# Decoder layer with a top-4-of-32 expert stage on one core: the end of the expert loop reordered, and its large weight transfers stopped two experts earlier

## The chip, the cores and the metric

The kernel runs on one core of a Trainium2 chip. The metric is device time in microseconds (us) of one execution, the median of several runs.

## The reference

One decoder layer over 256 tokens of width 1024 in float32: a hybrid mixer, cross-attention into 256 memory tokens, and a mixture of experts; at the end one RMSNorm. What matters here is the expert stage, which takes most of the time because all 32 experts' weights (12.6 MB each) are read from HBM:

```python
x = x + hybrid_mixer(rms_norm(x, norm_mix[l]), ...)
x = x + cross_attention(rms_norm(x, norm_xattn[l]), memn, w_q[l], w_kv[l], w_o[l])
xn = rms_norm(x, norm_moe[l]).reshape(B_ * S_, D_)
x = x + moe(xn, w_router[l], b_router[l], w_gate_up[l], b_gate_up[l], w_down[l], b_down[l])
...
# in moe: every token goes to its 4 best experts, weighted with a softmax over the 4 logits
hact = clamped_swiglu(xb @ w_gate_up[e] + b_gate_up[e])   # 1024 -> 2 x 1024
return hact @ w_down[e] + b_down[e]                       # 1024 -> 1024
...
return rms_norm(x, norm_final)
```

## The kernel before

The mixer and the attention take the first third of the time and are not touched. Then a loop called a round runs over the 32 experts. In a round each expert computes up to 64 of its tokens (SLOTS); there is one round here. All five engines run programs of their own, written out by hand, and wait for one another on semaphores. Nothing is scheduled by a planner.

**Weights.** An expert has eight chunks of gate/up weights and four chunks of down weights, each 128 x 2048 float32 (1 MB). SyncE (its queue is SPq in the profile) issues all the transfers, one behind the other. Buffers hold two chunks ("pairs": split0, split1, split2, set1 for gate/up, called LATE; set0, scores, raw01, raw23 for down, called FIRST) or, over the same memory, four chunks ("quads"). In the first experts transfers are pairs (2048 KB). From expert QUAD_FROM = 6 on they are quads (4096 KB), and from expert QUAD_UNTIL = 28 on pairs again. In the quad stage SyncE asks for the gate/up weights and then the down weights of the same expert. In the last stage it asks for the gate/up weights of expert e + 1 and then the down weights of expert e, which is the order in which TensorE uses them, so there the down weights lie one expert later in the queue. The last transfers are the down weights of expert 31: one pair and two single chunks, the second single with a semaphore last_chunk of its own.

**TensorE (PE).** The block of expert e is: `gates` (eight chunks; before chunk 2 `turn_weights`, two small transposes of routing weights; before chunks 4 and 6 `output`, which scatters the rows of expert e - 2 back to their tokens with two matmuls a time), then `select` (gathers the tokens of expert e + 1), then the four down chunks of expert e - 1 with `turn` (transposes the activations of expert e) between the second and the third. Each chunk is four steps of two matmuls side by side (L1348 and L1349; rows of `down` and of `gate_up` have these lines alike). `turn` is L1405, `turn_weights` L1386, `output` L1397, `select` L1371.

**The other engines.** ScalarE copies the gate/up result out of PSUM (L670, it releases `turn`), takes the sigmoid (L681), and copies the down result (L677 as y_rows; the last one, of expert 31, is L693 as y_last). VectorE adds biases and forms the activations h (L1059 to L1075), and adds scattered rows to the residual `res` (L1097, one instruction for each half t of the tokens).

**The end of the program.** Behind the gates of expert 31 TensorE does `turn` of expert 31, the down chunks of expert 30 with `turn_weights` in the middle, the down chunks of expert 31 (with a second `turn_weights`), and a final scatter of both experts, 30 and 31, into the same PSUM banks (L1493). For each half t it runs two matmuls for expert 30 (`wturned`, `y_rows`) and two for expert 31 (`wturned_last`, `y_last`), which accumulate. Then follow the two additions, the squares of the final norm on ScalarE (L698), its scaling on VectorE (L1153, L1154) and the stores of the two halves.

Of the kernel before, what the change touches and what calls it, by code (L numbers as in the profile page):

```python
# [17 lines left out]
TT = T // P  # L18
# [6 lines left out]
EXPERTS = 32  # L25
# [3 lines left out]
CHUNK = 2048  # L29
BANK = 512  # L30

SLOTS = 64
ROUNDS = T // SLOTS
GU_CHUNKS = KT
# [4 lines left out]
BLOCKS = EXPERTS + 1  # L39
GROUPS = P // EXPERTS  # L40
ABSENT = -3.0e38
OUT_BANK = (6, 2)
# [94 lines left out]
LATE = ("split0", "split1", "split2", "set1")  # L137
QUADS = ("late0", "late1", "first0", "first1")

QUAD_FROM, QUAD_UNTIL = 6, 28  # L140


def initial_slot(r, k):
# [10 lines left out]
def gate_quad(r, e, k):  # L154

    return QUADS[k // 4], r * (QUAD_UNTIL - QUAD_FROM) + e - (QUAD_FROM - 1)


def down_slot(r, i, half, j, late):

    return FIRST[2 * half + j // 2], r * (6 - half) + i + 2 - half - (11 if late else 0)


def down_quad(r, i, half):

    return QUADS[2 + half], r * 11 + i - (QUAD_FROM // 2 - 1)


def build(nc, x, mem, cols, consts, dense, bgu, b_router, w_router, norm_final, w_gate_up, w_down, b_down, out):
# [3 lines left out]
    with ctx:  # L173
# [84 lines left out]
        def carve(n):  # L258
# [26 lines left out]
            rstd_done router_scaled gmat_zero wone_zero gate_in gate_exp picked gmat_done bd_placed route_done  # L285
            onehot_ready sel_done x_ready gated_out turned
            gate_biased up_biased gate_ready up_ready lin_ready sig_ready h_ready
            last_chunk y_ready wone_ready wone_turned wturned_ready out_first out_done added fin_sq fin_root result
            written""".split()
        S = {n: sem(n) for n in names}  # L290
        in_x = [sem(f"in_x{t}") for t in range(TT)]
# [19 lines left out]
        def _(sp):  # L311
# [68 lines left out]
            with sp.Fori(0, n) as r:  # L380
                for kk in range(2):
                    used(r, 0, DN_CHUNKS + 2 * kk + 1)
                    load_down(0, 0, kk)

                def next_gate_up(e):
                    for kk in range(GU_CHUNKS // 2):
                        used(r, e, 2 * kk + 1)
                        load_gate_up(LATE[kk], e + 1, kk)

                def next_gate_up_quads(e):  # L390
                    for q in range(2):
                        used(r, e, 4 * q + 3)
                        load_gate_up_quad(e + 1, q)

                with sp.Fori(0, QUAD_FROM // 2 - 1) as i:
                    for half in range(2):
                        e = i * 2 + (1 + half)
                        next_gate_up(e)
                        for jj in range(DN_CHUNKS // 2):
                            used(r, e, GU_CHUNKS + 2 * jj + 1)  # L400
                            load_down(i + 1, half, jj)
                with sp.Fori(QUAD_FROM // 2 - 1, QUAD_UNTIL // 2 - 1) as i:
                    for half in range(2):
                        e = i * 2 + (1 + half)
                        next_gate_up_quads(e)
                        used(r, e, PER_EXPERT - 1)
                        load_down_quad(i + 1, half)
                next_gate_up(QUAD_UNTIL - 1)
                for e in range(QUAD_UNTIL, EXPERTS - 1):
                    next_gate_up(e)  # L410
                    for jj in range(DN_CHUNKS // 2):
                        load_down(e // 2, e % 2, jj)
                used(r, EXPERTS - 2, PER_EXPERT - 1)
                load_down(EXPERTS // 2 - 1, 1, 0)
                for i in range(2):
                    rows = half_of(down_rows(EXPERTS - 1), 1)
                    sp.dma_start(flat[FIRST[3]][:, i * CHUNK:(i + 1) * CHUNK], rows[:, i * CHUNK:(i + 1) * CHUNK])\
                        .then_inc(S["last_chunk"] if i else filled[FIRST[3]], 16)
                sp.dma_start(fin_g, norm_final).then_inc(S["in_fin"], 16)
                with sp.If(r + 1 < n):  # L420
                    for kk in range(2):
                        used(r, EXPERTS - 1, GU_CHUNKS + 2 * kk + 1)
                        load_gate_up(INITIAL[kk], 0, kk)
                    for kk in range(2):
                        used(r, EXPERTS, 2 * kk + 1)
                        load_down(0, 1, kk)
                    sp.wait_ge(S["added"], 2 * (r + 1) * BLOCKS + 2)
                    load_gate_up("early0", 0, INITIAL.index("early0"))
                    sp.wait_ge(S["in_fin"], (r + 1) * 16)
                    load_gate_up("early1", 0, INITIAL.index("early1"))  # L430
                    for kk in range(GU_CHUNKS // 2):
                        used(r, EXPERTS - 1, 2 * kk + 1)
                        load_gate_up(LATE[kk], 1, kk)
# [725 lines left out]
        def _(pe):  # L1159
# [181 lines left out]
            def chunk_ready(at, fills, i):  # L1341

                pe.wait_ge(filled[at], fills * 16)
                return flat[at][:, i * CHUNK:(i + 1) * CHUNK]
# [6 lines left out]
            def gate_up(w, k):  # L1351
                for b in range(2):
                    last = halves(b, x32[:, k, :], w[:, b * BANK:(b + 1) * BANK],
                                  w[:, D + b * BANK:D + (b + 1) * BANK], k == 0, k == KT - 1)
                last.then_inc(S["chunk_used"], 1)

            def down(w, j, h=h32, bank=4):
                for f in range(2):
                    k = 2 * j + f
                    last = halves(bank, h[:, k, :], w[:, f * D:f * D + BANK], w[:, f * D + BANK:(f + 1) * D], k == 0,  # L1360
                                  k == KT - 1)
                last.then_inc(S["chunk_used"], 1)
# [27 lines left out]
            def output(r, e, t):  # L1390

                if t == 0:
                    pe.wait_ge(S["wturned_ready"], r * BLOCKS + e)
                    pe.wait_ge(S["y_ready"], r * BLOCKS + e)
                for h in range(2):
                    mine = slice(h * SLOTS, (h + 1) * SLOTS)
                    last = nc.tensor.matmul(ps[:, OUT_BANK[t] + h, :], wturned[mine, t, :], y_rows[mine, :], start=True,  # L1397
                                            stop=True)
                last.then_inc(S["out_done"] if t else S["out_first"], 1)
# [15 lines left out]
            with pe.Fori(0, n) as r:  # L1415
# [3 lines left out]
                select(r, 1)  # L1419
                turn(r, 0)  # L1420

                def gates(r, e, quads=False, late=False):

                    input_ready(r, e)
                    for k in range(GU_CHUNKS):
                        if k == 2:
                            turn_weights(r, e)
                        if k == 4:
                            output(r, e, 0)
                        if k == 6:  # L1430
                            pe.wait_ge(S["up_biased"], r * EXPERTS + e)
                            output(r, e, 1)
                        gate_up(chunk_ready(*gate_quad(r, e, k), k % 4) if quads
                                else chunk_ready(*gate_slot(r, e, k, late), k % 2), k)

# [28 lines left out]
                    expert(r, i, 0, late=True)  # L1464
                    expert(r, i, 1, late=True)
                last_pair = EXPERTS // 2 - 1
                gates(r, EXPERTS - 1, late=True)
                pe.sem_inc(S["sel_done"], 1)
                pe.wait_ge(S["added"], 2 * (r * BLOCKS + EXPERTS - 1) + 2)
                turn(r, EXPERTS - 1)  # L1470
                pe.wait_ge(S["h_ready"], r * EXPERTS + EXPERTS - 1)
                down(down_chunk(r, last_pair, 0, 0, late=True), 0)
                down(down_chunk(r, last_pair, 0, 1, late=True), 1)
                turn_weights(r, EXPERTS)
                down(down_chunk(r, last_pair, 0, 2, late=True), 2)
# [2 lines left out]
                down(down_chunk(r, last_pair, 1, 0, late=True), 0, h32_last, 0)  # L1478
                turn_weights(r, EXPERTS + 1, 7)
                down(down_chunk(r, last_pair, 1, 1, late=True), 1, h32_last, 0)  # L1480
                down(down_chunk(r, last_pair, 1, 2, late=True), 2, h32_last, 0)
                pe.wait_ge(S["last_chunk"], r * 16 + 16)
                down(down_chunk(r, last_pair, 1, 3, late=True), 3, h32_last, 0)
                pe.wait_ge(S["wturned_ready"], r * BLOCKS + EXPERTS + 1)
                pe.wait_ge(S["y_ready"], r * BLOCKS + EXPERTS)
                pe.wait_ge(S["up_biased"], (r + 1) * EXPERTS)
                for t in range(TT):
                    for i, (w, y) in enumerate(((wturned, y_rows), (wturned_last, y_last))):
                        if i and t == 0:
                            pe.wait_ge(S["y_ready"], r * BLOCKS + EXPERTS + 1)  # L1490
                        for h in range(2):
                            mine = slice(h * SLOTS, (h + 1) * SLOTS)
                            last = nc.tensor.matmul(ps[:, OUT_BANK[t] + h, :], w[mine, t, :], y[mine, :], start=i == 0,  # L1493
                                                    stop=i == 1)
                    last.then_inc(S["out_done"] if t else S["out_first"], 2)
                with pe.If(r + 1 < n):
                    select(r + 1, 0)

# [64 lines left out]
```

## Time and profile before

| | |
|---|---|
| median of 3 runs | 1261.13 us (1261.08 to 1261.58) |
| profiled execution | 1260.81 us, of which the span from first to last instruction is 1259.0 us |
| TensorE busy | 1185.5 us (94%), with matmuls that are pipelined and whose ends are modelled |
| VectorE, ScalarE busy | 479.0 us (38%), 250.4 us (20%) |
| read from HBM | 459.76 MB |
| granted TensorE clock | mean 0.994 of full speed |

Times in a row are counted from the start of the span. A row of a timeline gives start, duration, engine, line, operation and, in brackets, how long the engine had been idle before it and what ended that. "Issue to landing" of a transfer is the time from SyncE's instruction to the last byte, so a long one means that transfers are queued ahead of it. Matmul durations overlap; the pace is read from their starts.

### The profile page before, as it was taken

The numbers are of one execution on the slowest core, as the hardware profiler recorded it, in microseconds if no ns is written. First come the engines' busy times: TensorE is split into PE (matmuls) and PEld (weight loads), VectorE is DVE, ScalarE is ACT, GpSimd is POOL, SyncE is SP. The second block draws the span as 40 slices with busy tenths as digits, with TensorE's granted clock in tenths as the row PEclk, the third lists the DMA queues.
The fourth block names the chain that finished last, engine by engine and source line by source line (L and its number), as shares of the span: only waits on it lengthen the run. The fifth ranks groups of instructions, "written<-read, shape, count | busy, mean of one in ns | idle before, by whom it ended". The sixth has DMA issues, their size and how long they took to land.

```text
span 1259.0 us, 18164 instructions
## 1 busy us (share of the span) xinstructions
PE 1185.5 (94%) x7504; PEld 612.3 (49%) x7504; DVE 479.0 (38%) x741; ACT 250.4 (20%) x353; POOL 5.6 (0%) x12
## 2 busy tenths in 40 slices
PE   8999999999899999999999998999899999999997
PEld 7999998998533333333333333333333333333332
DVE  6867867655422322222222232222222222232223
ACT  6339544544410100000010001000000010001002
POOL 0000100000000000000000000000000000000000
PEclk9999999999999999999999999999999999999999
DMA  8525646645879999999999999999999999999995
GB/s 328 197 101 201 246 165 268 243 159 201 366 312 428 429 426 433 433 432 433 432 430 431 431 431 433 430 431 432 433 433 433 433 432 430 431 426 426 429 426 246
DMA packets 27340, 461.46 MB, mean 367 GB/s; under 512 B 3217, under 2 KB 3361, under 8 KB 4513
## 3 DMA queue, kind: packets, MB, share of 16 engines
q1 hardware_dynamic: 26784, 460.16, 87.3%
q8 instruction: 35, 0.57, 0.2%
q0 software_dynamic: 224, 0.54, 0.1%
q10 hardware_dynamic: 288, 0.12, 0.0%
q14 instruction: 9, 0.07, 0.0%
HBM read 459.76 MB, written 1.05 MB: 366 GB/s over the span
## 4 chain that ended last, share of the span: by engine, by line
PE 62%; DMA 36%; ACT 1%; issue 1%; DVE 1%; SPq 0%; DVEq 0%; ACTq 0%
DMA late<-in_w_gate_up 36%; PE ps L1348 29%; PE ps L1213 5%; PE ps L1214 5%; PE ps L1215 5%; PE ps L1397 3%; PE ps L1234 2%; PE ps L1232 2%; PE ps L1233 2%; PE ps L1248 2%; PE ps L1371 1%; PE ps L1405 1%; PE ps L1179 1%; PE ps L1301 1%; PE ps L1281 1%
## 5 line engine op out<-in xcount | busy, mean ns | idle before, releaser
L1348 PE MATMUL ps<-late,s 128*64 128x512 f32 x1264 | 578.3, 601 | 55.1 <-DMA late<-in_w_gate_up 54.0
L1349 PE MATMUL ps<-late,s 128*64 128x512 f32 x1264 | 578.4, 601 | 0.0
L1348 PEld LDWEIGHTS ps<-late,s 128*64 128x64 f32 x1264 | 161.6, 137 | 410.3 <-issue 318.1
L1097 DVE TENSOR_TENSOR res<-res,ps 128x1024 f32<-128x1024 f32 x64 | 78.2, 1221 | 243.8 <-PE ps L1397 236.4
L1213 PE MATMUL ps<-act_hi,whi 128*128 128x256 f32 x576 | 163.9, 284 | 3.9 <-DVE act_lo L754 1.7
L1214 PE MATMUL ps<-act_lo,whi 128*128 128x256 f32 x576 | 163.0, 283 | 0.0
L1215 PE MATMUL ps<-act_hi,wlo 128*128 128x256 f32 x576 | 162.9, 283 | 0.0
L1349 PEld LDWEIGHTS ps<-late,s 128*64 128x64 f32 x1264 | 161.6, 137 | 0.0
L670 ACT ACTIVATE early<-ps 128x512 f32<-128x512 f32 x64 | 34.7, 594 | 555.0 <-PE ps L1349 555.0
L773 DVE TENSOR_TENSOR wlo<-raw,whi 128x2048 fp32r<-128x2048 f32 x47 | 107.4, 2290 | 51.9 <-ACT whi L503 51.8
L1348 PE MATMUL ps<-raw,s 128*64 128x512 f32 x256 | 116.7, 598 | 0.0
L1349 PE MATMUL ps<-raw,s 128*64 128x512 f32 x256 | 116.7, 598 | 0.0
L1213 PEld LDWEIGHTS ps<-act_hi,whi 128*128 128x128 f32 x576 | 110.5, 192 | 4.7 <-issue 4.6
L1214 PEld LDWEIGHTS ps<-act_lo,whi 128*128 128x128 f32 x576 | 110.5, 192 | 0.1
L1215 PEld LDWEIGHTS ps<-act_hi,wlo 128*128 128x128 f32 x576 | 110.5, 192 | 0.0
L503 ACT ACTIVATE whi<-raw 128x2048 fp32r<-128x2048 f32 x47 | 89.8, 1913 | 82.6 <-PE ps L1215 45.9
L1059 DVE TENSOR_TENSOR early<-ps,bgu_sb 128x512 f32<-128x512 f32 x64 | 41.2, 686 | 123.3 <-PE ps L1405 123.3
L1047 DVE TENSOR_TENSOR s<-ps,col 128x512 f32<-128x512 f32 x33 | 22.8, 692 | 131.3 <-PE ps L1371 128.9
L677 ACT ACTIVATE early<-ps 128x512 f32<-128x512 f32 x32 | 19.1, 597 | 267.1 <-PE ps L1349 267.1
L1397 PE MATMUL ps<-early 64*128 64x512 f32 x248 | 70.0, 641 | 0.0
L1348 PEld LDWEIGHTS ps<-raw,s 128*64 128x64 f32 x256 | 32.5, 136 | 58.8 <-issue 57.8
L1371 PEld LDWEIGHTS ps<-s 128*128 128x128 bf16 x1536 | 47.0, 98 | 26.7 <-issue 26.7
(195 smaller groups left out, 846.7 us busy)
## 6 DMA issues: line engine op xcount, KB each, us to landing
late<-in_w_gate_up SPq DMA_DIRECT2D x44, 4096.0 KB, 21.0
late<-in_w_gate_up SPq DMA_DIRECT2D x38, 2048.0 KB, 15.8
raw<-in_dense SPq DMA_DIRECT2D x51, 1024.0 KB, 4.8
late<-in_w_down SPq DMA_DIRECT2D x11, 4096.0 KB, 20.6
raw<-in_w_down SPq DMA_DIRECT2D x11, 4096.0 KB, 20.6
late<-in_w_down SPq DMA_DIRECT2D x10, 2048.0 KB, 16.3
raw<-in_w_down SPq DMA_DIRECT2D x9, 2048.0 KB, 19.2
early<-in_w_gate_up SPq DMA_DIRECT2D x2, 2048.0 KB, 9.2
```

The lines of the kernel that those rows point to most:

```text
L503: nc.scalar.activation(whi[m % SPL][:, :], raw[:, n % RAW, :], ACT.Copy)\
L670: nc.scalar.activation(gated[:, b * BANK:(b + 1) * BANK], ps[:, b, :], ACT.Copy)\
L773: V.tensor_tensor(wlo[m % SPL][:, :], raw[:, SPLIT_CHUNKS[m] % RAW, :], whi[m % SPL][:, :].bitcast(F32), ALU.subtract).then_inc(S["dense_l ...
L1059: V.tensor_tensor(dst, both_halves[:, :, n, :], b.broadcast_to([P, KT, SLOTS]), ALU.add).then_inc(S[name], 1)
L1097: V.tensor_tensor(res[:, t, :], res[:, t, :], ps[:, OUT_BANK[t]:OUT_BANK[t] + 2, :].rearrange("p b n -> p (b n)"), ALU.add)\
L1213: nc.tensor.matmul(o, w_hi[:, k, cut], hi[:, k, :], start=k == 0, stop=False)
L1214: nc.tensor.matmul(o, w_hi[:, k, cut], lo[:, k, :], start=False, stop=False)
L1215: last = nc.tensor.matmul(o, w_lo[:, k, cut], hi[:, k, :], start=False, stop=k == KT - 1)
L1348: nc.tensor.matmul(ps[0:SLOTS, bank, :], x_tile, lower, start=start, stop=stop)
L1349: return nc.tensor.matmul(ps[SLOTS:P, bank, :], x_tile, upper, start=start, stop=stop)
L1371: last = nc.tensor.matmul(ps[:, 5, k * SLOTS:(k + 1) * SLOTS], xpart[n][:, t, k * P:(k + 1) * P], onehot[:, t, :], start=n == 0 and t == 0 ...
L1397: last = nc.tensor.matmul(ps[:, OUT_BANK[t] + h, :], wturned[mine, t, :], y_rows[mine, :], start=True, stop=True)
```

## The change

Six edits, all in the last experts of a round:

1. QUAD_UNTIL goes from 28 to 26: the weights of experts 26 and 27 arrive as pairs, in the order of the last stage. The counts of fills in `down_slot` and `down_quad` follow.
2. The last gate/up pair of expert 31 (chunks 6 and 7) is two transfers of one chunk, the second with a semaphore last_gate.
3. TensorE waits for last_gate before chunk 7 of expert 31.
4. The first down chunk of expert 30 comes before `turn` of expert 31, no longer behind it.
5. The scatter of expert 30 (four matmuls, both halves) comes before the last two down chunks of expert 31.
6. The scatter of expert 31 (four matmuls) is what is left behind the last chunk.

```diff
-QUAD_FROM, QUAD_UNTIL = 6, 28
+QUAD_FROM, QUAD_UNTIL = 6, 26
...
-    return FIRST[2 * half + j // 2], r * (6 - half) + i + 2 - half - (11 if late else 0)
+    return FIRST[2 * half + j // 2], r * (7 - half) + i + 2 - half - (10 if late else 0)
...
                 for e in range(QUAD_UNTIL, EXPERTS - 1):
-                    next_gate_up(e)
+                    if e < EXPERTS - 2:
+                        next_gate_up(e)
+                    else:
+                        for kk in range(GU_CHUNKS // 2 - 1):
+                            used(r, e, 2 * kk + 1)
+                            load_gate_up(LATE[kk], e + 1, kk)
+                        used(r, e, GU_CHUNKS - 1)
+                        for i in range(2):
+                            rows = half_of(gate_rows(EXPERTS - 1, 1), 1)
+                            sp.dma_start(flat[LATE[3]][:, i * CHUNK:(i + 1) * CHUNK],
+                                         rows[:, i * CHUNK:(i + 1) * CHUNK])\
+                                .then_inc(S["last_gate"] if i else filled[LATE[3]], 16)
                     for jj in range(DN_CHUNKS // 2):
                         load_down(e // 2, e % 2, jj)
...
+                        if final and k == GU_CHUNKS - 1:
+                            pe.wait_ge(S["last_gate"], r * 16 + 16)
                         gate_up(chunk_ready(*gate_quad(r, e, k), k % 4) if quads
...
-                gates(r, EXPERTS - 1, late=True)
+                gates(r, EXPERTS - 1, late=True, final=True)
                 pe.sem_inc(S["sel_done"], 1)
+                pe.wait_ge(S["h_ready"], r * EXPERTS + EXPERTS - 1)
+                down(down_chunk(r, last_pair, 0, 0, late=True), 0)
                 pe.wait_ge(S["added"], 2 * (r * BLOCKS + EXPERTS - 1) + 2)
                 turn(r, EXPERTS - 1)
-                pe.wait_ge(S["h_ready"], r * EXPERTS + EXPERTS - 1)
-                down(down_chunk(r, last_pair, 0, 0, late=True), 0)
                 down(down_chunk(r, last_pair, 0, 1, late=True), 1)
...
                 down(down_chunk(r, last_pair, 1, 1, late=True), 1, h32_last, 0)
+                pe.wait_ge(S["wturned_ready"], r * BLOCKS + EXPERTS + 1)
+                pe.wait_ge(S["y_ready"], r * BLOCKS + EXPERTS)
+                pe.wait_ge(S["up_biased"], (r + 1) * EXPERTS)
+
+                def both_outputs(w, y, first):
+                    for t in range(TT):
+                        for h in range(2):
+                            mine = slice(h * SLOTS, (h + 1) * SLOTS)
+                            last = nc.tensor.matmul(ps[:, OUT_BANK[t] + h, :], w[mine, t, :], y[mine, :], start=first,
+                                                    stop=not first)
+                        if not first:
+                            last.then_inc(S["out_done"] if t else S["out_first"], 2)
+                both_outputs(wturned, y_rows, True)
                 down(down_chunk(r, last_pair, 1, 2, late=True), 2, h32_last, 0)
                 pe.wait_ge(S["last_chunk"], r * 16 + 16)
                 down(down_chunk(r, last_pair, 1, 3, late=True), 3, h32_last, 0)
-                pe.wait_ge(S["wturned_ready"], r * BLOCKS + EXPERTS + 1)
-                pe.wait_ge(S["y_ready"], r * BLOCKS + EXPERTS)
-                pe.wait_ge(S["up_biased"], (r + 1) * EXPERTS)
-                for t in range(TT):
-                    for i, (w, y) in enumerate(((wturned, y_rows), (wturned_last, y_last))):
-                        if i and t == 0:
-                            pe.wait_ge(S["y_ready"], r * BLOCKS + EXPERTS + 1)
-                        for h in range(2):
...
+                pe.wait_ge(S["y_ready"], r * BLOCKS + EXPERTS + 1)
+                both_outputs(wturned_last, y_last, False)
```

On TensorE's program, from the end of the down chunk 1 of expert 31 to the end of the round, before the change (raw01 and raw23 hold the down weights of expert 31; the transposed `wone` is what L1386 writes; L1493 with input `early` is the scatter of expert 30, with input `s` that of expert 31):

```order
L1386 MATMUL ps<-cst,s 128x128 [waits added,wone_ready]
...
L1348 MATMUL ps<-raw,s 64x512 [waits filled_raw01]
...
L1348 MATMUL ps<-raw,s 64x512 [waits filled_raw23]
...
L1348 MATMUL ps<-raw,s 64x512 [waits filled_raw23,last_chunk]
...
L1493 MATMUL ps<-early 128x512 [waits up_biased,y_ready,wturned_ready]
L1493 MATMUL ps<-early 128x512
L1493 MATMUL ps<-s 128x512 [waits y_ready]
L1493 MATMUL ps<-s 128x512
L1493 MATMUL ps<-early 128x512 x2
L1493 MATMUL ps<-s 128x512 x2
```

The same stretch after the change (every line of TensorE's program stands 9 to 11 lines lower in the new file, so L1348 is L1359, L1386 is L1397 and L1493 is L1502):

```order
L1397 MATMUL ps<-cst,s 128x128 [waits added,wone_ready]
...
L1359 MATMUL ps<-raw,s 64x512 [waits filled_raw01]
...
L1502 MATMUL ps<-early 128x512 [waits up_biased,y_ready,wturned_ready]
L1502 MATMUL ps<-early 128x512 x3
L1359 MATMUL ps<-raw,s 64x512 [waits filled_raw23]
...
L1359 MATMUL ps<-raw,s 64x512 [waits filled_raw23,last_chunk]
...
L1502 MATMUL ps<-s 128x512 [waits y_ready]
L1502 MATMUL ps<-s 128x512 x3
```

The four matmuls of expert 30's scatter have moved ahead of the two chunks that wait for raw23, and the four of expert 31 stand together at the end.

On SyncE's program, the requests for expert 31's gate/up weights, the down weights of expert 30 and the first of expert 31, before:

```order
L328 DMA late<-in_w_gate_up 128x4096 [waits chunk_used]
L362 DMA late<-in_w_down 128x4096 x2
L352 REGISTER_ALU
L362 DMA raw<-in_w_down 128x4096 [waits chunk_used]
L417 DMA raw<-in_w_down 128x2048 x2
```

And after, where the last gate/up pair is now L419:

```order
L419 DMA late<-in_w_gate_up 128x2048 [waits chunk_used]
L419 DMA late<-in_w_gate_up 128x2048
L362 DMA late<-in_w_down 128x4096 x2
L352 REGISTER_ALU
L362 DMA raw<-in_w_down 128x4096 [waits chunk_used]
```

The order of bytes in the queue is the same there; one request has become two. At the other end of the stretch the loop of quads ends one iteration (two experts) earlier, and SyncE's program has 12 requests of pairs where six of quads stood.

## Rows read from the trace of the kernel before

**Rows 1.** Page, part 4: the chain that ended last, by engine.

```profile
PE 62%; DMA 36%; ACT 1%; issue 1%; DVE 1%; SPq 0%; DVEq 0%; ACTq 0%
```

**Rows 2.** Windows: stretch, length, engines' busy us, granted clock, DMA share, GB/s.

```profile
1018.00:1076.00 58.00, 53.05 (x326) 18.94 (x324) 15.48 (x28) 4.40 (x8) 0.00 (x0) 1.00 1.00 431
1160.00:1218.00 58.00, 58.00 (x350) 20.83 (x348) 16.86 (x31) 5.52 (x10) 0.00 (x0) 1.00 1.01 428
```

**Rows 3.** Timeline of SyncE's queue: requests for weights, quads, then pairs.

```profile
1008.67 0.33 SPq L358 DMA_DIRECT2D late<-in_w_gate_up  x1
...
1105.78 0.33 SPq L366 DMA_DIRECT2D raw<-in_w_down  x1
...
1138.19 13.57 SPq L328 DMA_DIRECT2D late<-in_w_gate_up  x4
...
1164.57 13.57 SPq L328 DMA_DIRECT2D late<-in_w_gate_up  x4
...
1213.87 0.33 SPq L362 DMA_DIRECT2D raw<-in_w_down  x1
1214.24 0.91 SPq L417 DMA_DIRECT2D raw<-in_w_down  x2
```

**Rows 4.** DMA issues of 1008.67, 1105.78, 1138.19, 1213.87, 1214.24: KB, us to landing.

```profile
late<-in_w_gate_up SPq DMA_DIRECT2D x1, 4096.0 KB, 20.6
...
raw<-in_w_down SPq DMA_DIRECT2D x1, 4096.0 KB, 20.6
...
late<-in_w_gate_up SPq DMA_DIRECT2D x1, 2048.0 KB, 13.1
...
raw<-in_w_down SPq DMA_DIRECT2D x1, 2048.0 KB, 25.6
...
raw<-in_w_down SPq DMA_DIRECT2D x2, 1024.0 KB, 28.7
```

**Rows 5.** Timeline of TensorE behind the gates of expert 31.

```profile
1231.69 1.09 PE L1405 MATMUL ps<-cst,early 128*128 128x128 f32 x8 [1.19 <-ACT early L670]
...
1240.15 0.59 PE L1348 MATMUL ps<-raw,s 128*64 128x512 f32 x1
...
1247.11 0.59 PE L1348 MATMUL ps<-raw,s 128*64 128x512 f32 x1
...
1247.64 1.13 PE L1493 MATMUL ps<-early 64*128 64x512 f32 x4
...
1248.60 1.02 PE L1493 MATMUL ps<-s 64*128 64x512 f32 x4
```

**Rows 6.** Timeline of TensorE around one half of a scatter between gate chunks.

```profile
1224.84 0.59 PE L1348 MATMUL ps<-late,s 128*64 128x512 f32 x1
...
1225.26 0.59 PE L1348 MATMUL ps<-late,s 128*64 128x512 f32 x1
...
1225.79 1.13 PE L1397 MATMUL ps<-early 64*128 64x512 f32 x4
...
1227.33 0.59 PE L1348 MATMUL ps<-late,s 128*64 128x512 f32 x1
```

**Rows 7.** Timeline of ScalarE and VectorE at the end of the program.

```profile
1247.76 0.60 ACT L693 ACTIVATE s<-ps 128x512 f32<-128x512 f32 x1 [6.70 <-PE ps L1349]
...
1249.76 1.22 DVE L1097 TENSOR_TENSOR res<-res,ps 128x1024 f32<-128x1024 f32 x1 [6.89 <-PE ps L1493]
...
1251.48 1.22 DVE L1097 TENSOR_TENSOR res<-res,ps 128x1024 f32<-128x1024 f32 x1 [0.50 <-PE ps L1493]
```

**Rows 8.** Timeline of TensorE, three waits and what follows; windows row of one.

```profile
1048.74 0.64 PE L1348 MATMUL ps<-late,s 128*64 128x512 f32 x1 [1.43 <-DMA late<-in_w_gate_up]
...
582.48 0.91 PE L1348 MATMUL ps<-late,s 128*64 128x512 f32 x1 [2.39 <-DMA late<-in_w_gate_up]
...
586.37 0.59 PE L1348 MATMUL ps<-late,s 128*64 128x512 f32 x1
...
582.70:586.10 3.40, 3.40 (x10) 0.98 (x8) 0.00 (x0) 0.00 (x0) 0.00 (x0) 0.50 1.05 453
```

More of the change, by code:

```diff
@@ L159, in down_slot @@
 def down_slot(r, i, half, j, late):
-    return FIRST[2 * half + j // 2], r * (6 - half) + i + 2 - half - (11 if late else 0)
+    return FIRST[2 * half + j // 2], r * (7 - half) + i + 2 - half - (10 if late else 0)
 def down_quad(r, i, half):
-    return QUADS[2 + half], r * 11 + i - (QUAD_FROM // 2 - 1)
+    return QUADS[2 + half], r * 10 + i - (QUAD_FROM // 2 - 1)
 def build(nc, x, mem, cols, consts, dense, bgu, b_router, w_router, norm_final, w_gate_up, w_down, b_down, out):
@@ L287, in build @@
             gate_biased up_biased gate_ready up_ready lin_ready sig_ready h_ready
-            last_chunk y_ready wone_ready wone_turned wturned_ready out_first out_done added fin_sq fin_root result
+            last_gate last_chunk y_ready wone_ready wone_turned wturned_ready out_first out_done added fin_sq fin_root result
             written""".split()
@@ L1420, in _, with gates @@
                 turn(r, 0)
-                def gates(r, e, quads=False, late=False):
+                def gates(r, e, quads=False, late=False, final=False):
                     input_ready(r, e)
@@ L1483, in _ @@
                 down(down_chunk(r, last_pair, 1, 3, late=True), 3, h32_last, 0)
-                pe.wait_ge(S["wturned_ready"], r * BLOCKS + EXPERTS + 1)
-                pe.wait_ge(S["y_ready"], r * BLOCKS + EXPERTS)
-                pe.wait_ge(S["up_biased"], (r + 1) * EXPERTS)
-                for t in range(TT):
-                    for i, (w, y) in enumerate(((wturned, y_rows), (wturned_last, y_last))):
-                        if i and t == 0:
-                            pe.wait_ge(S["y_ready"], r * BLOCKS + EXPERTS + 1)
-                        for h in range(2):
[L1492 to L1495, printed above, removed]
+                pe.wait_ge(S["y_ready"], r * BLOCKS + EXPERTS + 1)
+                both_outputs(wturned_last, y_last, False)
                 with pe.If(r + 1 < n):
```

## The prediction

> **What bounds the kernel now.** I read the chain of waits first, then the windows, then the transfers one by one, then the end of TensorE's timeline. The chain lies on TensorE and on the gate/up transfers, and on little else [rows 1]. The windows say which of the two rules where: in two experts of the quad stage TensorE was busy 53.05 of 58 us beside a full DMA (431 GB/s), in a stretch of the same length near the end 58.00 of 58 (428 GB/s) [rows 2]. So the middle waits for weights, and the end does not wait at all, though DMA is full there too.
>
> The transfers say why. Quads land as they are issued, from 1008.67 + 20.6 = 1029.27 to 1105.78 + 20.6 = 1126.38, ten of them in 97.11 us: 9.71 each, 4.856 for half of one [rows 3, 4]. The first pair of expert 29 lands at 1138.19 + 13.1 = 1151.29, the first down pair of expert 31 at 1213.87 + 25.6 = 1239.47. By the order of requests 18 pairs lie between, so a pair takes 88.18 / 18 = 4.899 us and an expert of six pairs 29.39. TensorE's own pace is the distance of two equal requests, which wait for its gate chunks: 1164.57 - 1138.19 = 26.38 us [rows 3]. It therefore gains on nothing; it uses up a lead. In the last stage the down weights lie one expert later in the queue, so on entering it the gate/up weights arrive two pairs, some 9.7 us, earlier than TensorE needs them, and it loses 29.39 - 26.38 = 3.01 us of that with each expert. What is left is seen at the end: the down pair of expert 31 lands at 1239.47 and its first matmul starts at 1240.15 [rows 4, 5]. The lead is 0.68 us, with four chunks, a `turn_weights` and the final scatter still to do. The two single chunks behind that pair have a median of 28.7 us from requests at 1214.24 and about 1214.72 [rows 3, 4], so their mid-point is 1243.2, and at half a pair each they land near 1242.0 and 1244.4.
>
> **The change part by part.**
>
> Quads end at expert 26. The lead starts two experts sooner, so TensorE would come to the last down pair 0.68 - 2 x 3.01 = -5.3 us after its landing, that is, 5.3 us before it. From somewhere in expert 30 on it waits for weights, and what it gains is capped by the landing. That moves as well: six quads become twelve pairs, each 4.899 instead of 4.856, so 12 x 0.043 = 0.52 us later, 1239.99. Matmuls start some 0.06 behind a landing (my allowance), so at 1240.05 instead of 1240.15: **-0.1 us**. The bounds: no loss of DMA pace gives 1239.53 (-0.6). The slowest pace that rows give, from the last quad to this pair in 23 landings, (1239.47 - 1126.38) / 23 = 4.917, gives 1240.27 (+0.1). I take the middle, since it is the pace of the stretch itself.
>
> First down chunk of expert 30 ahead of `turn`, and the split gate/up pair. `turn` had TensorE idle for 1.19 us, until ScalarE had copied the gate result [rows 5]; a chunk of four steps now covers that copy. Both edits save time on TensorE only where it is late. It is early: by the queue the second down pair of expert 30 lands at 1239.99 - 4.90 = 1235.1, and its two chunks of four steps (0.43 us each, [rows 6]) end near 1238.6, before the pair of expert 31 is there. I cost them at nothing. Their cover is the wait for that pair, 1.4 us; without it the first would be worth 1.2. The extra request and wait are a few instructions on queues that hold some 25 us of transfers [rows 4].
>
> The scatter of expert 30 ahead of the last two chunks. Its price on TensorE is read from half a scatter between gate chunks. Steps of a chunk start 0.42 to 0.43 apart (1224.84, 1225.26), and the second step behind the scatter starts at 1227.33, 2.07 after the last one ahead of it [rows 6]. Two steps would take 0.86 of that, so two scatter matmuls cost 1.21 us, of which their own two steps are 0.86 and the switches of operands 0.35. Four together cost 4 x 0.43 + 0.35 = **2.07 us**; bounds 1.72 (no switches) and 2.42 (two halves as measured). Does a wait cover it? From 1240.05 the first two chunks and `turn_weights` take 2 x 1.72 + 0.5 (from 1240.15 to 1247.11 lie 15 steps of 0.43 and one `turn_weights` [rows 5], so 0.51 for that), to 1244.0. The next chunk has landed by then, at 1242.0 + 0.5. So nothing covers it: all 2.07 lie on the path, and the last two chunks run behind it, with their weights long there (1244.4 + 0.5 against 1247.8).
>
> What it waits for is ready: `y_rows` needs the end of expert 30's chunks (1238.6) and a 0.60 us copy, the transposed weights a short VectorE copy behind `turn_weights`.
>
> The end of the program. Before, the first half of expert 30's scatter ran while ScalarE copied `y_last`: it started at 1247.64, the copy at 1247.76, and expert 31's matmuls at 1248.60 [rows 5, 7]. Taking it out from under that copy gains nothing. The other half stood between the two additions: they start 1249.76 and 1251.48, and the second waited 0.50 for TensorE [rows 7]. Now the second pair of matmuls ends one pair of steps, 0.86, behind the first, sooner than the first addition of 1.22 us. So the additions run back to back, the second at about 1251.03 by the old clock: **-0.45 us**. The norm's scaling waits for the second addition and moves with it, as long as ScalarE's squares of the first half end before that, and they lie behind the first addition. Bounds: 0 (if ScalarE's chain rules) and 0.6 (the 0.50 and what lies around).
>
> Sum: -0.10 + 2.07 - 0.45 = +1.5 us. Against the profiled execution's 1260.81 that is 1262.3. The median of the runs lies 0.32 higher, so I put the median after at 1262.6, 0.12% slower. With all bounds on one side: -0.6 + 1.72 - 0.6 = +0.5 and 0.1 + 2.42 - 0 = +2.5, so 1261.6 to 1263.7. A measurement of this kernel can tell about 0.2% (2.5 us) from no change, so most of this counts as none.
>
> **The rivals.**
>
> The scatter is free. If something holds chunk 2 of expert 31 until 1246, or if the down pair of expert 31 comes early enough for TensorE to run into that wait, the 2.07 vanish and -0.1 - 0.45, with up to 0.5 from the landing, remain: about -1.0, 1260.1. Against it stands the landing of 1242.0 and a DMA that is full in both windows [rows 2, 4]: earlier landings have no source. For it: the two landings are a mid-point and a halved pair. Chance 0.12.
>
> The clock falls (the other side). TensorE now waits at the end, where it never did. A wait of 2.39 us was followed by a stretch at a granted clock of 0.50, the lower level of 1.2 GHz, and 5 steps took 586.37 - 582.48 = 3.89 us, not 2.15: 1.74 lost [rows 8]. A wait of 1.43 was followed by matmuls of the usual length [rows 8]. My waits are 0.9 to 1.4 each, of which the last, for expert 31's down pair, is the one that counts: behind it every step is on the path. Above some value between 1.43 and 2.39 the price is +1.7 on top of +1.5: 1264.4, slower by 0.26%. A landing that is 1 us later than I put it would do. Chance 0.11.
>
> Transfers cost by the piece. If each request had a fixed cost on the queue, seven more of them would show. The rows bound it: two pairs take 9.80, one quad 9.71, so 0.09 for a piece, which is what the sum has. The Trainium skill speaks against the edit here: DMA: Bandwidth & Descriptors, section "Anatomy of one DMA", gives about 2.0 us fixed for each DMA beside the bytes (measured on another issue path), and by that, an estimate, seven pieces cost 14 us. The trace does not agree where requests are queued this deep: 0.09, not 2.0. As a mechanism of this kernel it would need a queue that drains between pieces, and issue to landing of 13.1 to 28.7 says there are three to six pieces waiting [rows 4]. It would give 1275; chance 0.01.
>
> **How the numbers follow.** The forecast has 0.72, the free scatter 0.12, the falling clock 0.11, the pieces 0.01, and 0.04 are left for gains that I don't see. The range has to hold the forecast's bounds and reaches to the free scatter below, 1260.0, and a little above 1263.7; the clock stays mostly outside: 1260.0 to 1264.0. Slower by over 0.2%: the clock, the pieces and the edge of the forecast, 0.14. Faster by over 0.2%: 0.04. No change that can be told: 0.82.
>
> **What the profile after would show.** Right: TensorE's timeline has waits for gate/up and down transfers from expert 30 on, the last for raw01 just before the first down chunk of expert 31, near 1240; four L1502 matmuls on `early` from about 1244 with no idle time on either side beyond 0.1; the last chunk's final step near 1249.1, 2 us later than 1247.11; additions 1.3 apart, not 1.72. Wrong: a wait for raw23 right behind the early scatter (then it was covered), a window near 1240 with a clock below 1, or a first matmul of expert 31's down weights that starts more than 0.5 us from 1240.05, which would mean that DMA, not the order of TensorE's work, moved the end.

## The result, and the profile after

The changed kernel takes 1263.67 us (median of 12 runs, 1262.74 to 1266.37) against 1261.30 (12 runs, 1260.92 to 1261.70): 2.37 us more, a ratio of 1.002 with a 95% interval of 1.0012 to 1.0027. That is at the edge of what a measurement of this kernel tells from no change. Run again beside other kernels it was 1.95 us above the kernel before (1.0016, 1.0007 to 1.0025). The forecast was 1262.6, 1.5 us more, in a range of 1260.0 to 1264.0.

The profiled execution took 1263.62 us with a span of 1261.7. Its windows, in the order of [rows 2] (length, busy us of PE, PEld, DVE, ACT, POOL, clock, DMA share, GB/s):

```profile
1160.00:1218.00 58.00, 54.28 (x330) 19.22 (x328) 16.35 (x33) 4.40 (x8) 0.00 (x0) 1.00 1.01 428
1218.00:1240.00 22.00, 20.27 (x94) 6.39 (x90) 7.32 (x12) 1.72 (x3) 0.00 (x0) 1.00 1.00 423
```

The late stretch in which TensorE was busy for 58.00 of 58 us now has 3.7 us of idle time. Its timeline says what that waits for:

```profile
1182.50 0.64 PE L1359 MATMUL ps<-late,s 128*64 128x512 f32 x1 [0.36 <-DMA late<-in_w_gate_up]
...
1231.50 0.64 PE L1359 MATMUL ps<-late,s 128*64 128x512 f32 x1 [1.54 <-DMA late<-in_w_down]
...
1241.29 0.64 PE L1359 MATMUL ps<-raw,s 128*64 128x512 f32 x1 [1.01 <-DMA raw<-in_w_down]
```

From the gate chunks of expert 30 (1182.50) on, TensorE runs into the landings, nine times in all, up to the first down chunk of expert 31 at 1241.29. The transfers behind that, as in [rows 3, 4], are the last quad, the first pair and the down pair of expert 31. Their requests on SyncE's queue:

```profile
1047.71 0.33 SPq L366 DMA_DIRECT2D raw<-in_w_down  x1
...
1052.64 0.34 SPq L328 DMA_DIRECT2D late<-in_w_gate_up  x1
...
1210.67 0.33 SPq L362 DMA_DIRECT2D raw<-in_w_down  x1
```

And their sizes and times to landing, in the same order:

```profile
raw<-in_w_down SPq DMA_DIRECT2D x1, 4096.0 KB, 20.6
...
late<-in_w_gate_up SPq DMA_DIRECT2D x1, 2048.0 KB, 22.1
...
raw<-in_w_down SPq DMA_DIRECT2D x1, 2048.0 KB, 30.6
```

They land at 1068.31, 1074.74 and 1241.27, to some 0.05 us, since a row gives the time to landing in tenths: the first pair takes 6.43 us behind the last quad, and the last pair is used as soon as it is there. The end of TensorE's timeline answers to [rows 5]:

```profile
1244.86 0.59 PE L1359 MATMUL ps<-raw,s 128*64 128x512 f32 x1
...
1245.39 1.99 PE L1502 MATMUL ps<-early 64*128 64x512 f32 x8
...
1247.31 0.64 PE L1359 MATMUL ps<-raw,s 128*64 128x512 f32 x1
...
1250.36 0.59 PE L1359 MATMUL ps<-raw,s 128*64 128x512 f32 x1
```

The early scatter (L1502 on `early`, eight records for four matmuls) stands between two chunks with no wait on either side. From the last step ahead of it to the first one behind it are 2.45 us, where a step is 0.43: it costs 2.02, and 0.05 more on the step after it. Then the chain of waits to the end (start, us, what; small pieces left out):

```profile
1251.01 0.61 ACT s L704
...
1251.66 1.15 PE ps L1502 x4
...
1252.93 1.23 DVE res L1108
...
1254.18 1.23 DVE res L1108
```

The two additions start 1.25 apart, not 1.72 as in [rows 7]. Between the two profiled executions the last step of the last chunk moved by 1250.36 - 1247.11 = 3.25 and the second addition by 1254.18 - 1251.48 = 2.70, which is the whole difference of the spans. So: 1.14 from a later start of expert 31's down chunks, 2.07 from the early scatter, 0.04 from steps, -0.55 given back by the additions.

### The profile page after: what moved, and what is told of

Its sections match the earlier page's. It is cut to its first block, busy times and chain, and to the rows that moved or that the text cites. A ratio compares the mean times of both kernels' runs of the same rounds, so it can differ in the third digit from the quotient of the medians.

```text
span 1261.7 us, 18162 instructions
## 1 busy us (share of the span) xinstructions
PE 1184.5 (94%) x7504; PEld 612.3 (49%) x7504; DVE 478.7 (38%) x741; ACT 250.4 (20%) x353; POOL 5.4 (0%) x12
## 3 DMA queue, kind: packets, MB, share of 16 engines
HBM read 459.76 MB, written 1.05 MB: 365 GB/s over the span
## 4 chain that ended last, share of the span: by engine, by line
PE 60%; DMA 38%; DVE 1%; issue 1%; ACT 0%; SPq 0%; DVEq 0%
DMA late<-in_w_gate_up 35%; PE ps L1359 28%; PE ps L1224 6%; PE ps L1225 6%; PE ps L1226 6%; PE ps L1408 3%; DMA raw<-in_w_down 2%; PE ps L1244 2%; PE ps L1245 2%; PE ps L1243 2%; PE ps L1259 2%; PE ps L1382 1%; PE ps L1416 1%; DMA raw<-in_dense 1%; PE ps L1312 1%
## 5 line engine op out<-in xcount | busy, mean ns | idle before, releaser
L1359 PE MATMUL ps<-late,s 128*64 128x512 f32 x1264 | 575.2, 598 | 58.9 <-DMA late<-in_w_gate_up 55.9
L1359 PEld LDWEIGHTS ps<-late,s 128*64 128x64 f32 x1264 | 160.7, 136 | 412.1 <-issue 312.6
L1359 PE MATMUL ps<-raw,s 128*64 128x512 f32 x256 | 116.9, 599 | 1.0 <-DMA raw<-in_w_down 1.0
L1359 PEld LDWEIGHTS ps<-raw,s 128*64 128x64 f32 x256 | 32.3, 136 | 60.4 <-issue 57.5
```

Source lines behind the costliest of these rows:

```text
L1359: nc.tensor.matmul(ps[0:SLOTS, bank, :], x_tile, lower, start=start, stop=stop)
```

## The experiments

The theory: the early scatter lies on the path and costs some 1.6 us net, and the earlier end of the quads lets the landings set the start of the last down chunks. The rival: the transfers alone moved the end, and the scatter is covered by them. Differences below are medians against the kernel before on the same chip; their intervals are some 0.09% (1.1 us) to either side, so the profiles decide where a part is smaller than that. Each kernel has one profiled execution, the changed kernel two.

**The scatter put back.** The changed kernel, with the scatter of both experts at the end as before:

```diff
-both_outputs(wturned, y_rows, True)
 down(down_chunk(r, last_pair, 1, 2, late=True), 2, h32_last, 0)
...
-both_outputs(wturned_last, y_last, False)
+for t in range(TT):
+    for i, (w, y) in enumerate(((wturned, y_rows), (wturned_last, y_last))):
...
```

> The changed kernel with the final scatter written as before: both experts' matmuls behind the last chunk, everything else changed. Theory (the early scatter lies on the path, 2.1 us, and gives back 0.5 at the end; the rest of the change only moves the landing of the last down pair): 1.5 us less than the changed kernel, so about 0.8 us above the kernel before, 1262.1. Rival (the later landings alone moved the end, and the early scatter is covered by them): the time stays at that of the changed kernel or rises by the 0.5 that the additions lose, 2.4 to 2.9 us above the kernel before.

Measured: 1262.13, +0.67 (1.0007, 0.9998 to 1.0016). The rival wanted 2.4 or more. Its profile starts the last down chunks as late as the changed kernel's, 1241.10 and a wait of 1.02, and its additions are 1.72 apart again:

```profile
1241.10 0.64 PE L1359 MATMUL ps<-raw,s 128*64 128x512 f32 x1 [1.02 <-DMA raw<-in_w_down]
...
1248.10 0.59 PE L1359 MATMUL ps<-raw,s 128*64 128x512 f32 x1
```

From the first step to the last are 7.00 us, in the changed kernel 1250.36 - 1241.29 = 9.07. So the scatter is 2.07 on TensorE, with the start left as it is.

**Only the early scatter.** The kernel before with edits 5 and 6 alone:

```diff
+both_outputs(wturned, y_rows, True)
 down(down_chunk(r, last_pair, 1, 2, late=True), 2, h32_last, 0)
...
+both_outputs(wturned_last, y_last, False)
```

> The kernel before with the early scatter of expert 30 alone. Theory: +2.07 - 0.5 = +1.6 us against the kernel before, with no wait behind the early scatter. Rival (the scatter is covered by a wait for the last chunks): -0.5 to 0.

Measured: 1262.92, +1.41 (1.0011, 1.0002 to 1.0020), with no wait behind the scatter. The theory holds and the rival doesn't, if narrowly: the interval begins at +0.25 us. But its profile has a wait that I had not expected in a kernel with the old order and quads up to 28, and it is for the down pair of expert 31:

```profile
1241.13 0.64 PE L1348 MATMUL ps<-raw,s 128*64 128x512 f32 x1 [0.22 <-DMA raw<-in_w_down]
```

**Only the earlier end of the quads.**

```diff
-QUAD_FROM, QUAD_UNTIL = 6, 28
+QUAD_FROM, QUAD_UNTIL = 6, 26
...
```

The counts of fills follow, as in the change.

> The kernel before with quads ending at expert 26 and nothing else. Theory: TensorE is early by some 5 us and waits; the first matmul of expert 31's down weights starts right behind the landing of their pair, 1240.1 if six quads made into twelve pairs cost 0.5 us of landing, 1241.3 if the 6.4 us between the last quad and the first pair that the changed kernel's profile shows recurs; time -0.1 to +1.1 us against the kernel before, +0.8 by the medians. Rival (the transfers make the whole loss): +2.9 us. Rival (nothing but TensorE's order matters): 0.

Measured: 1261.87, +0.41 (1.0003, 0.9994 to 1.0012). Not 2.9; between the two values of the theory, and the interval does not tell it from 0. The profile shows the wait of 1.20 for raw01, and the 6.5 us behind the last quad again:

```profile
1242.13 0.64 PE L1348 MATMUL ps<-raw,s 128*64 128x512 f32 x1 [1.20 <-DMA raw<-in_w_down]
```

That the end of the quads matters at all, against the rival with 0, is shown by the run with quads up to 30 below.

**Only the reordering.** The changed kernel with quads up to 28:

```diff
-QUAD_FROM, QUAD_UNTIL = 6, 26
+QUAD_FROM, QUAD_UNTIL = 6, 28
...
```

> The changed kernel with quads up to expert 28 again, so the reordering and the split gate/up pair alone. Theory: the down chunk ahead of turn saves up to 0.6 us (then the landing of the pair at 1239.5 stops it), the early scatter costs 2.1 and gives back 0.5: +0.9 to +1.0 us against the kernel before, 1262.2. Rival (transfers make the loss, the scatter is covered): -0.6 to -1.1 us.

Measured: 1262.85, +1.39 (1.0012, 1.0003 to 1.0021). The sign is the theory's; it had 0.9 to 1.0, which the interval takes in. TensorE waits 1.05 us for expert 31's down pair, so the early down chunk of expert 30 saved time only to wait for it:

```profile
1240.90 0.64 PE L1359 MATMUL ps<-raw,s 128*64 128x512 f32 x1 [1.05 <-DMA raw<-in_w_down]
```

**Only the early down chunk of expert 30.**

```diff
+pe.wait_ge(S["h_ready"], r * EXPERTS + EXPERTS - 1)
+down(down_chunk(r, last_pair, 0, 0, late=True), 0)
 pe.wait_ge(S["added"], 2 * (r * BLOCKS + EXPERTS - 1) + 2)
 turn(r, EXPERTS - 1)
-pe.wait_ge(S["h_ready"], r * EXPERTS + EXPERTS - 1)
-down(down_chunk(r, last_pair, 0, 0, late=True), 0)
```

> The kernel before with the first down chunk of expert 30 ahead of turn of expert 31 and nothing else. Theory: a chunk covers ScalarE's copy, 1.2 us saved on TensorE, of which the landing of expert 31's down pair lets 0.6 through: -0.6 us, and a wait of about 0.6 us for raw01 appears. Rival (turn comes later, so the activations of expert 31 are late): no gain or a loss, with a wait for VectorE ahead of expert 31's first down chunk.

Measured: 1261.54, +0.08 (1.0000, 0.9991 to 1.0009). The expected -0.6 was not seen, though the interval of 1.1 us to either side takes it in; the profile has to decide. It was not the rival either: there is no wait for VectorE ahead of that chunk, only this one:

```profile
1241.42 0.64 PE L1348 MATMUL ps<-raw,s 128*64 128x512 f32 x1 [1.03 <-DMA raw<-in_w_down]
```

The copy is covered, TensorE comes 1.0 us early, and all of it goes into the landing, in this execution. So I take the landings of all the profiles together. Time in us, to some 0.1, from the landing of the last quad to that of expert 31's down pair (where that is two single transfers, of the second):

```
quads up to 28 (23 pairs):  113.09 before | 114.20 | 114.10 | 114.01 | 114.16
quads up to 26 (35 pairs):  172.96 after  | 172.96 | 172.92 | 172.93
quads up to 30 (11 pairs):   55.36
```

In the first row stand the kernel before, the reordering, the early down chunk, the early scatter and the last version below. The kernel before's profiled execution is the odd one: its pairs came 1.0 us sooner than in the four other kernels with quads up to 28 (two of which have one request more). Over 4.89 us for each pair, nine of the ten profiles lose 1.6 to 1.8 us between these two landings, whether 11, 23 or 35 pairs lie between, and this one loses 0.6. It was also a quick execution: of the 72 other runs of the kernel before, 7 took 1260.81 us or less. Two experts more in pairs add 172.94 - 114.12 = 58.8 us, where six quads took 58.26 (six times 9.71): 0.56 us, and 58.8 again from 30 to 28.

**The quads up to 30**, the edit in the other direction:

```diff
-QUAD_FROM, QUAD_UNTIL = 6, 28
+QUAD_FROM, QUAD_UNTIL = 6, 30
...
```

The loop over the experts of the last stage goes from TensorE's program, since no pass of it is left.

> The kernel before with quads up to expert 30, the edit in the other direction, and nothing else. Theory (in the last stage TensorE uses up a lead of 9.7 us at 3 us an expert, and where the quads end sets whether TensorE or the landings rule the end): TensorE leaves its last wait for a quad two experts, 58.3 us, later and has two experts less, 52.8 us, to do without waits: +5.5 us against the kernel before, with the last down weights landed some 6 us before they are used. Rival (the last landing sets the end in any case): -0.5 us, six quads in place of twelve pairs.

Measured: 1266.34, +4.83 (1.0039, 1.0025 to 1.0053). The rival is out. The down pair of expert 31 is there at 1240.27, and its first step is 5.67 us later. The request and the step in the timeline, then the transfer's size and time to landing:

```profile
1219.67 0.33 SPq L362 DMA_DIRECT2D raw<-in_w_down  x1
...
1245.94 0.59 PE L1348 MATMUL ps<-raw,s 128*64 128x512 f32 x1
```

```profile
raw<-in_w_down SPq DMA_DIRECT2D x1, 2048.0 KB, 20.6
```

So where the quads end does decide which of the two rules the end: at 30 TensorE by 5.7 us, at 28 nearly neither, at 26 the landings.

**A version that takes the good parts.** Quads up to 28, the early down chunk, and:

```diff
-load_down(EXPERTS // 2 - 1, 1, 0)
+for i in range(2):
+    rows = half_of(down_rows(EXPERTS - 1), 0)
+    sp.dma_start(flat[FIRST[2]][:, i * CHUNK:(i + 1) * CHUNK], rows[:, i * CHUNK:(i + 1) * CHUNK])\
+        .then_inc(filled[FIRST[2]] if i else S["first_down"], 16)
...
+half_output(wturned, y_rows, 1, True)
 down(down_chunk(r, last_pair, 1, 2, late=True), 2, h32_last, 0)
...
```

Of expert 30's scatter only the matmuls of the second half of the tokens (t = 1) stand ahead of the last two chunks.

> Quads up to expert 28, the down chunk ahead of turn, the first down pair of expert 31 in two single transfers with a semaphore of its own for the first, and only the second half of expert 30's scatter ahead of the last two chunks. Theory: the first chunk starts up to 2.4 us sooner, when TensorE is ready; the wait that this opens before the third chunk covers the half scatter (1.2 us), and the additions run back to back (-0.5): -0.4 to -0.9 us against the kernel before. Rival (TensorE's work alone sets the end): +1.2 - 0.6 - 0.5 = +0.1.

Measured: 1261.02, -0.49 (0.9997, 0.9988 to 1.0006): the expected size, but told neither from no change nor from the rival's +0.1. Its profile starts the chunks at 1239.34, with the single there since 1238.09 (1213.89 + 24.2), so TensorE rules again, as the rival has it. The wait that was to cover the half scatter did not open: the third chunk had landed at 1243.04 and TensorE came to the half scatter at 1243.39. So what there is comes from the earlier start and the additions, less the 1.2 us of the half scatter, and not from the cover that I expected. Against the profiled execution of the kernel before that is -0.8 + 1.2 - 0.5 = -0.1, and both spans are 1259.0: that this version is faster is not shown.

**The changed kernel again**, with no edit.

> The changed kernel once more, unaltered, beside the others. Theory: the parts add up, 0.4 to 0.8 for the earlier end of the quads and 1.5 for the scatter: +2.0 us, within 0.5, against the kernel before; the first pair behind the last quad lands 6.4 us after it if that belongs to the change, 5.1 to 5.4 if it comes and goes from run to run.

Measured: 1263.46, +1.95 (1.0016, 1.0007 to 1.0025), and the two parts measured alone make 0.41 + 1.41 = +1.82. The first pair lands 6.23 us behind the last quad. All four profiles with quads up to 26 have 6.2 to 6.5 there, but with quads up to 28 it is 5.1 (before), 6.3, 5.3, 6.4 and 5.6, so a gap of that size is not the change's own, and it does not add to the times in the list, which are level within each row but for the first.

## Why the prediction was right, and what it mis-sized

**What bounds the end.** That TensorE's lead shrinks by 3 us an expert and where it starts decides the end was right in mechanism; the kernel with quads up to 30 gave +4.8 where the same arithmetic gives +5.5. That the lead left at the end was 0.68 us was a reading of one execution whose pairs landed 1.0 us sooner than in four others. In the kernel before TensorE comes to that step 113.77 us after the last quad (1240.15 - 1126.38). With the 114.0 to 114.2 that the pair took in the other four there is no lead, and the one of them that has the same order up to that point (the early scatter alone) does wait, by 0.22. That the kernel before waits as well in most of its own executions is likely but not shown, with one profile of it.

**Quads end at expert 26: -0.1 was the mis-sized term.** The cost of twelve pairs for six quads was right (0.52 forecast, 0.56 measured). But against it stood TensorE's own 1240.15 as the old start, with the lead counted in. Between the two profiled executions the landing moved by 1241.27 - 1239.47 = 1.80 us: 0.19 came from further ahead (the last quad at 1068.31, where 1126.38 less six quads is 1068.12), 0.56 from the pairs, and 1.03 from the sooner landings of that one execution, which sums to 1.78. Less the 0.68 of lead, that is the 1.14 by which the start moved. By the medians the edit alone is +0.41, with an interval that takes in both. Against an execution with the usual landings there is no lead to take off and the term is the 0.56 itself: 0.56 + 2.07 - 0.55 = +2.1, and +1.95 and +2.37 were measured. The median stayed within the range by 0.3 us, and 3 of the 12 runs lie above it.

By my own sign (a start more than 0.5 from 1240.05) DMA moved the end too in that execution, and in the second profile of the changed kernel, with a start at 1240.43, it did not. The sign was badly put: in both the start comes 173.0 us after the last quad's landing and behind a wait of 1.01 for the pair, and the last quad landed 0.86 sooner in the second. The landings set that start in both.

**The early down chunk and the split gate/up pair: nothing, right.** The cover is real, and with quads up to 28 what it saves goes into the wait for expert 31's down pair (1.03 and 1.05 us). In the changed kernel the wait of 1.01 is no sign of a saving: the earlier quads alone, without the edit, wait 1.20.

**The early scatter: +2.07, right.** 2.07 in the profile of the changed kernel and between it and the kernel with the scatter put back. Nothing covered it.

**The additions: -0.45, right** (0.55 measured, of which 0.08 lies between ScalarE's copy and the first addition, 1.92 us where it was 2.00).

**The rivals.** The free scatter fell with every kernel that has it: +1.4 alone, +1.4 with the reordering. The clock did not fall: the windows above are at 1.00 with waits of up to 1.54, and 1.59 in the second profile was followed by steps of the usual pace. The prediction held that a landing 1 us later would do. The last one came 1.3 us later than forecast (1241.27 against 1239.99), and the wait for it stayed at 1.01, since the pairs ahead of it came later too (the one before it at 1236.4, not 1235.1) and held TensorE. Nor does the length of the wait alone decide, as the prediction has it with its value between 1.43 and 2.39: earlier in the changed kernel's profile a wait longer than the 2.39 of [rows 8] was followed by the full clock.

```profile
495.28 0.64 PE L1359 MATMUL ps<-late,s 128*64 128x512 f32 x1 [3.86 <-DMA late<-in_w_gate_up]
...
495.30:499.30 4.00, 4.00 (x20) 1.31 (x22) 0.00 (x0) 0.00 (x0) 0.00 (x0) 1.00 0.95 410
```

Transfers don't cost by the piece here: the changed kernel's seven pieces more moved the landing of the last pair by no more than the 0.56 us of its pairs. The Trainium skill gives some 2.0 us fixed for each DMA, on another issue path (DMA: Bandwidth & Descriptors, "Anatomy of one DMA"). The runs do not agree with it where requests take 14 to 35 us from issue to landing: 0.56 for seven more, not 14.

## What to carry to other kernels

Work that is moved ahead of the last loads is free only if those loads land later than the engine gets there; look at the landing of each, not at the DMA's busy share. The lead of one engine over another at the end is a small difference of two long paths, so read it from several executions before an edit is priced by it. And where something at the end hides under another engine's copy, as the first half of expert 30's scatter did, look for what taking it out from there would gain: here nothing.

## What the runs showed of the hardware

Pairs of 2 MB in a full queue land 4.89 us apart, with single gaps of 5.1 to 6.5 that differ between kernels with the same requests and between the two executions of the changed kernel (6.43 and 6.23). Counted by windows of 20 us, one transfer of instructions (16 KB) runs on the same DMA engines in most windows of the last stage, and none does in the quad stage's loop. The traces go one step further: each of the 12 gaps of 5.3 us or more, in nine of the ten profiles, has such a transfer in it, and two to six more of these in each profile meet no such gap. So they go together, but whether they make the gaps was not tested and stays open. In the changed kernel the start of the last down chunks follows the landing of their pair, so such a gap can go straight to the end. That this makes its runs uneven is not shown: they spread over 3.6 us where the kernel before, in the same set, spread over 0.8, but over 1.6 both in the other set.
